# Two input stages: which engine makes the low parts of the normalized input

## The chip, the cores and the metric

The kernel runs on one core of a Trainium2 chip. The metric is the device time of one execution in microseconds (us); lower is better. The core has several engines, each with its own instruction queue: TensorE (PE; its weight loads are listed apart as PEld), VectorE (DVE), ScalarE (ACT), GpSimd (POOL) and SyncE (SP, which here issues DMAs). They meet through semaphores: an instruction adds to one when it ends, and another engine waits for a count.

## What is computed

The program is a stack of two layers of one kind (stack A, 528 tokens with 16 meta tokens) followed by two layers of another (stack B, 512 tokens), on a model width of 1024. Each layer has a mixer and a feed-forward part. The change touches only the first step of each mixer: a normalization and the product with the input weights.

```python
def rms_norm(x, g):                       # stack B has the same as _rmsnorm
    y = xf * lax.rsqrt(jnp.mean(xf * xf, axis=-1, keepdims=True) + RMS_EPS)
    return (y * g.astype(jnp.float32)).astype(x.dtype)
...
u = rms_norm(h, pre_g)                    # stack A, mixer
z = jnp.einsum("bld,de->ble", u, w_in)
...
h = _rmsnorm(x, norm_attn[layer])         # stack B, mixer
proj = h @ w_in[layer]
```

## The kernel before

All products are made from float32 numbers that are split in two: a high part, rounded to the form that TensorE multiplies fast (F32R), and a low part, the rest. Of the four partial products three are made, so every operand of a matmul needs both parts: `product` (lines 161 to 164) multiplies high by high, high by low and low by high.

The input stages are `in_stage_a` (stack A) and `project_stage_b` (stack B), each run once per layer, so the two layers of each give four runs. Features lie on the 128 partitions, tokens along the row; the 1024 features are KD = 8 parts k of 128. Weights come through a ring of two slots in SBUF, loaded by SP; a slot holds two lots, and a lot is the weights of 128 output features for all eight parts. For each lot ScalarE rounds the high part (`weight_high`, line 145; line 2198 in stage B) and VectorE subtracts it for the low part (`weight_low`, line 152). TensorE then runs over the eight parts of the lot and adds up in PSUM: six matmuls of 264 columns per part in stage A, three of 512 in stage B.

At the start of each input stage the normalized input must be made, while TensorE waits. For each part k:

- VectorE scales: `scaled_h[k] = h[k] * gain[k] * rstd` (line 1420 in A, 2255 in B), and signals `shaped`.
- ScalarE rounds this to `u_hi[k]` (line 1324 in A, 2209 in B), and signals `shaped_high`.
- The low part is `u_lo[k] = scaled_h[k] - u_hi[k]`. For even k VectorE makes it (line 1425 in A, 2260 in B) and signals `shaped_low[0]`; for odd k GpSimd makes it (line 1521 in A, 2282 in B) and signals `shaped_low[1]`.
- In lot 0, TensorE waits ahead of part k for `shaped_low[k % 2]`.

VectorE's order is written out: the scaling of part k, then, two steps behind, the low part of an even part; the low part of weight lot 0 after the second scaling, that of lot 1 behind all of this. ScalarE's order is the high part of lot 0, the eight roundings, the high part of lot 1. TensorE can't begin lot 1 before its low part is there. In stage B four small matmuls (line 2170, they turn a bias block) stand between lots 0 and 1. Behind its subtractions GpSimd fills tiles with constants (lines 1524 to 1528 in A; 2284 and 2292 in B); those of line 2292 write on the tile `v_tm`, which holds `scaled_h` until then, and so wait for all eight low parts. In stage A `scaled_h` lies in the tile `arena_a`.

Of the kernel before, what the change touches and what calls it, by code (L numbers as in the profile page):

```python
# [22 lines left out]
F32 = mybir.dt.float32  # L23
F32R = mybir.dt.float32r
ALU = mybir.AluOpType
# [5 lines left out]
KD = D // P  # L31
# [40 lines left out]
def pass_waits(eng, S):  # L72


    eng.sem_inc(S["passed"], 1)
# [72 lines left out]
def weight_low(nc, dve, W, layer, buf, slot, at, n, part):  # L148


    dve.wait_ge(W["w_hi"].sem, W["w_hi"].at(layer, part))
    nc.vector.tensor_tensor(W["lo"][:, buf, 0:n], W["tiles"][:, slot, at:at + n], W["hi"][:, buf, 0:n].bitcast(F32),  # L152
                            ALU.subtract).then_inc(W["w_lo"].sem, 1)
# [1019 lines left out]
def in_stage_a(nc, S, G, W, layer, A, M, h):  # L1173
# [4 lines left out]
    u_hi, u_lo = M["u"]  # L1178
# [26 lines left out]
    shaped, shaped_high, shaped_low = S["in_scaled"], S["in_high"], S["in_low"]  # L1205
    scaled_h = S["scratch"]
    with nc.Block() as block:
        @block.sync
        def _(sp):
            full = W["full"]  # L1210
            sp.dma_start(M["cols"], A["cols_a"][layer]).then_inc(S["cols_in"].sem, 16)
            for j in range(12):

                sp.wait_ge(w_lo.sem, w_lo.at(layer, 2 * j + 2 if j < 5 else QK + 2 * (j - 5)))
                src = A["win"][layer, j + 2] if j < 10 else A["wout"][layer, j - 10]
                sp.dma_start(W["tiles"][:, j % 2, :], src).then_inc(full[j % 2], 16)
# [165 lines left out]
        def _(dve):  # L1382
# [10 lines left out]
            def low(p, it=0):  # L1393
                weight_low(nc, dve, W, layer, p % 2, slot_of(p) % 2, half_of(p) * LOT, LOT, it * 4 + (p + 1))
# [23 lines left out]
            for k in range(KD + 2):  # L1418
                if k < KD:
                    nc.vector.scalar_tensor_tensor(out=scaled_h[:, k, :], in0=h[:, k, :], scalar=gain[:, k:k + 1],  # L1420
                                                   in1=S["rstd"][:, :], op0=ALU.mult, op1=ALU.mult).then_inc(shaped.sem, 1)
                if k >= 2 and k % 2 == 0:

                    dve.wait_ge(shaped_high.sem, shaped_high.at(layer, k - 1))
                    nc.vector.tensor_tensor(u_lo[:, k - 2, :], scaled_h[:, k - 2, :], u_hi[:, k - 2, :].bitcast(F32),  # L1425
                                            ALU.subtract).then_inc(shaped_low[0].sem, 1)
                if k == 1:
                    low(0)
            low(1)
# [84 lines left out]
        @block.gpsimd  # L1514
        def _(pool):
            for w in M["u_wide"]:
                nc.gpsimd.memset(w[:, KD * TA:KD * TA + P].bitcast(F32), 0.0)
            for k in range(1, KD, 2):

                pool.wait_ge(shaped_high.sem, shaped_high.at(layer, k + 1))  # L1520
                nc.gpsimd.tensor_tensor(u_lo[:, k, :], scaled_h[:, k, :], u_hi[:, k, :].bitcast(F32),
                                        ALU.subtract).then_inc(shaped_low[1].sem, 1)
            for pair_ones in range(4):
                nc.gpsimd.memset(M["v"][:, :, pair_ones, DH:2 * DH], 1.0)
            nc.gpsimd.memset(S["ones"][:, :], 1.0)
            nc.gpsimd.memset(f_rows[:, :].bitcast(F32), 0.0).then_inc(S["f_cleared"].sem, 1)
            for w in M["qk"]:
                nc.gpsimd.memset(w[:, 8 * TA:8 * TA + P].bitcast(F32), 0.0)
# [570 lines left out]
def project_stage_b(nc, S, G, W, layer, A, M, h):  # L2099
# [5 lines left out]
    u_hi, u_lo = M["u"]  # L2105
# [12 lines left out]
    def lot_of(p):  # L2118

        width = n if p < FM else QUARTER * V_WIDTHS[(p - FM) // 4]  # L2120
        return p % 2, p // 2 % 2, p % 2 * width, width

    gain, gain_in, scaled_h = G["pre_gain"], G["gain_in"], S["scratch"]
    shaped, shaped_high, shaped_low = S["pj_scaled"], S["pj_rounded"], S["pj_rest"]
    with nc.Block() as block:
        @block.sync
        def _(sp):
            sp.dma_start(M["cols"], A["cols_b"][layer]).then_inc(S["cols_in"].sem, 16)
            for hd in range(HEADS_B):
                src = bass.AP(G["far_rows"].tensor, hd * FAR_LEN, [[CMP_STRIDE, CMP_PAD], [1, TB]])  # L2130
                sp.dma_start(M["far_shifted"][CMP_PAD * hd:CMP_PAD * (hd + 1), :], src).then_inc(S["far_in"].sem, 16)
            sp.dma_start(M["fixed_staged"], A["fixed_b"]).then_inc(S["fixed_in"].sem, 16)
            for js in range(2, 14):

                sp.wait_ge(w_lo.sem, w_lo.at(layer, 2 * (js - 1)))
                if js < 8 or js >= 12:
                    src = A["win_b"][layer, js] if js < 8 else A["wcmp"][layer, js - 12]
                else:
                    src = A["wv_b"][layer, js - 8][:, 0:2 * QUARTER * V_WIDTHS[(js - 8) // 2]]
                sp.dma_start(W["tiles"][:, js % 2, 0:src.shape[-1]], src).then_inc(W["full"][js % 2], 16)  # L2140

            sp.wait_ge(M["consts_in"], 32)
# [104 lines left out]
        @block.vector  # L2247
        def _(dve):
            def low(p):
                weight_low(nc, dve, W, layer, *lot_of(p), p + 1)  # L2250

            dve.wait_ge(gain_in.sem, gain_in.at(layer, DEPTH + 1))
            for k in range(KD + 2):
                if k < KD:
                    nc.vector.scalar_tensor_tensor(out=scaled_h[:, k, :], in0=h[:, k, :], scalar=gain[:, k:k + 1],
                                                   in1=S["rstd"], op0=ALU.mult, op1=ALU.mult).then_inc(shaped.sem, 1)
                if k >= 2 and k % 2 == 0:

                    dve.wait_ge(shaped_high.sem, shaped_high.at(layer, k - 1))
                    nc.vector.tensor_tensor(u_lo[:, k - 2, :], scaled_h[:, k - 2, :], u_hi[:, k - 2, :].bitcast(F32),  # L2260
                                            ALU.subtract).then_inc(shaped_low[0].sem, 1)
                if k == 1:
                    low(0)
            low(1)
            dve.wait_ge(S["cols_in"].sem, S["cols_in"].at(layer, 1))
            for p in range(LOTS - 2):
                low(p + 2)
                if p in L_SPLIT:
                    at = L_SPLIT.index(p)

                    dve.wait_ge(high_out.sem, high_out.at(layer, p + 1))
                    scale = DH ** -0.5 if p in L_QUERY else (DH // 2) ** -0.5 if p in L_HALF_QUERY else 1.0
                    nc.vector.scalar_tensor_tensor(out=fm_lo[:, at, :], in0=ps[:, p % 4, :], scalar=scale,
                                                   in1=fm_hi[:, at, :].bitcast(F32), op0=ALU.mult,
                                                   op1=ALU.subtract).then_inc(low_out.sem, 1)

        @block.gpsimd
        def _(pool):
            for k in range(1, KD, 2):

                pool.wait_ge(shaped_high.sem, shaped_high.at(layer, k + 1))
                nc.gpsimd.tensor_tensor(u_lo[:, k, :], scaled_h[:, k, :], u_hi[:, k, :].bitcast(F32),
                                        ALU.subtract).then_inc(shaped_low[1].sem, 1)
            nc.gpsimd.memset(M["cbias"][:, :, :, N_CMP:CMP_PAD], -NEG)

            for r in range(2):
                pool.wait_ge(shaped_low[r].sem, shaped_low[r].at(layer, KD // 2))
            pass_waits(pool, S)
            for at, n_pairs in ((V_MB, 2), (V_DF, 2), (V_SLC, 1), (V_WIN, 1)):
                groups = v[:, :, at:at + 192 * n_pairs].rearrange("p j (n g d) -> p j n g d", n=n_pairs, g=3)  # L2290
                for n_ in range(n_pairs):
                    nc.gpsimd.memset(groups[:, :, n_, 1, :], 1.0)
# [1286 lines left out]
```

## Time and profile before

| | |
|---|---|
| median of 3 runs | 3012.17 us (3007.57 to 3020.57) |
| the profiled execution | 3011.93 us |
| its span in the trace | 3010.2 us |
| TensorE matmuls | 2837.0 us busy (94%) |
| VectorE | 1429.2 us (47%) |
| ScalarE | 1061.7 us (35%) |
| GpSimd | 244.9 us (8%) |
| start of the four input stages (VectorE's first scaling) | 27.12, 762.68, 1500.36 and 2254.45 us |

Busy time is the time in which an engine carries out instructions. Waits are put down to the engine and line that let the waiting engine go on. Starts are in us from the beginning of the span. TensorE's granted clock is 1.00 at 2.4 GHz and 0.50 at 1.2 GHz.

### The profile page before, as it was taken

To read this page: it belongs to the slowest core of one execution; us is meant where nothing else is said; L and a number is where in the kernel's file an instruction comes from. 1 tells how busy PE (TensorE), PEld (TensorE's weight loads), DVE (VectorE), ACT (ScalarE), POOL (GpSimd) and SP (SyncE) were. 2 spreads that over 40 slices of the span, in tenths; PEclk is the share of its full clock that TensorE was granted. 3 is DMA by queue.
4 is the path that set the end of the run, shared out by engine and by line. 5 is a ranking of instruction groups with operands and counts; after the bars stand their busy time and mean duration, and the time that the engine had idled before them with its cause. 6 is when DMAs were issued, how large, how long until landed. Compare 5 with 4: busy or idle time off the path is not lost. (4 is left out here: it accounts for less than half of the span.)

```text
span 3010.2 us, 45331 instructions
## 1 busy us (share of the span) xinstructions
PE 2837.0 (94%) x18010; PEld 2418.0 (80%) x18010; DVE 1429.2 (47%) x2279; ACT 1061.7 (35%) x1478; POOL 244.9 (8%) x222
## 2 busy tenths in 40 slices
PE   7999899999898989999899889999999988999998
PEld 6986899999897789999787546788877754678886
DVE  3643477742663267772333553433423355443342
ACT  3244433322334443332233333432323333342232
POOL 1001300001100120001100022000010002200001
PEclk9988999999998999999999888999999988999999
DMA  3200322222220132222232001222222200122223
GB/s 124 97 29 15 133 84 85 92 89 84 76 84 15 43 120 85 96 75 99 87 131 102 29 1 43 84 98 98 98 90 97 106 29 1 54 85 92 94 96 112
DMA packets 44780, 236.98 MB, mean 79 GB/s; under 512 B 4894, under 2 KB 14750, under 8 KB 21872
## 3 DMA queue, kind: packets, MB, share of 16 engines
q1 hardware_dynamic: 34976, 222.09, 20.9%
q10 hardware_dynamic: 9680, 13.17, 1.3%
q8 instruction: 86, 1.41, 0.2%
q14 instruction: 38, 0.31, 0.0%
HBM read 233.09 MB, written 11.59 MB: 81 GB/s over the span
## 5 line engine op out<-in xcount | busy, mean ns | idle before, releaser
L161 PE MATMUL psum<-u_up_a_hi,w_a_hi 128*128 128x264 f32 x1408 | 378.5, 289 | 16.8 <-DVE u_up_a_lo L1883 15.8
L162 PE MATMUL psum<-u_up_a_lo,w_a_hi 128*128 128x264 f32 x1408 | 374.6, 286 | 0.0
L152 DVE TENSOR_TENSOR w_mlp_b_lo<-ring,w_mlp_b_hi 128x1024 fp32r<-128x1024 f32 x128 | 156.9, 1226 | 331.0 <-ACT w_mlp_b_hi L145 331.0
L152 DVE TENSOR_TENSOR w_a_lo<-ring,w_a_hi 128x1024 fp32r<-128x1024 f32 (+1 forms) x154 | 187.6, 1219 | 213.3 <-ACT w_a_hi L145 210.8
L164 PE MATMUL psum<-u_up_a_hi,w_a_lo 128*128 128x264 f32 x1408 | 286.8, 285 | 0.0
L161 PEld LDWEIGHTS psum<-u_up_a_hi,w_a_hi 128*128 128x128 f32 x1408 | 266.1, 189 | 23.9 <-issue 14.6
L145 ACT ACTIVATE w_a_hi<-ring 128x1024 fp32r<-128x1024 f32 (+1 forms) x154 | 161.4, 1049 | 298.2 <-PE psum L164 296.9
L162 PEld LDWEIGHTS psum<-u_up_a_lo,w_a_hi 128*128 128x128 f32 x1408 | 265.8, 189 | 0.4
L145 ACT ACTIVATE w_mlp_b_hi<-ring 128x1024 fp32r<-128x1024 f32 x128 | 135.6, 1060 | 301.4 <-PE psum L164 300.8
L164 PEld LDWEIGHTS psum<-u_up_a_hi,w_a_lo 128*128 128x128 f32 x1408 | 220.4, 189 | 0.0
L161 PE MATMUL psum<-u_up_b_hi,w_mlp_b_hi 128*128 128x512 f32 x512 | 201.0, 393 | 9.7 <-DVE u_up_b_lo L494 9.7
L162 PE MATMUL psum<-u_up_b_lo,w_mlp_b_hi 128*128 128x512 f32 x512 | 200.4, 391 | 0.0
L164 PE MATMUL psum<-u_up_b_hi,w_mlp_b_lo 128*128 128x512 f32 x512 | 200.4, 391 | 0.0
L161 PE MATMUL psum<-hid_b_hi,w_mlp_b_hi 128*128 128x512 f32 x512 | 199.3, 389 | 0.0
L164 PE MATMUL psum<-hid_b_hi,w_mlp_b_lo 128*128 128x512 f32 x512 | 199.2, 389 | 0.0
L162 PE MATMUL psum<-hid_b_lo,w_mlp_b_hi 128*128 128x512 f32 x512 | 199.2, 389 | 0.0
L161 PE MATMUL psum<-u_in_a_hi,w_a_hi 128*128 128x264 f32 x608 | 166.3, 293 | 23.6 <-DVE u_in_a_lo L1425 15.0
L162 PE MATMUL psum<-hid_a_lo,u_up_a_hi 128*128 128x264 f32 x660 | 173.9, 284 | 0.0
L161 PE MATMUL psum<-hid_a_hi,u_up_a_hi 128*128 128x264 f32 x660 | 173.3, 283 | 0.0
L162 PE MATMUL psum<-u_in_a_lo,w_a_hi 128*128 128x264 f32 x608 | 165.1, 291 | 0.0
L1857 DVE SCALAR_TENSOR_TENSOR y_a<-y_a,cols_a 128x528 f32<-128x528 f32 x176 | 135.3, 769 | 25.5 <-DVE y_a L1852 7.3
L161 PEld LDWEIGHTS psum<-u_in_a_hi,w_a_hi 128*128 128x128 f32 x608 | 118.2, 194 | 26.5 <-issue 23.2
(457 smaller groups left out, 6372.4 us busy)
## 6 DMA issues: line engine op xcount, KB each, us to landing
ring<-in_wup SPq DMA_DIRECT2D x44, 1024.0 KB, 4.9
ring<-in_wup_b SPq DMA_DIRECT2D x32, 1024.0 KB, 4.8
ring<-in_wdown_b SPq DMA_DIRECT2D x32, 1024.0 KB, 4.8
ring<-in_win SPq DMA_DIRECT2D x22, 1024.0 KB, 4.9
ring<-in_wdown SPq DMA_DIRECT2D x32, 704.0 KB, 4.1
ring<-in_win_b SPq DMA_DIRECT2D x12, 1024.0 KB, 4.8
near_copies<-near_rows ACTq DMA_DIRECT2D x2, 4608.0 KB
ring<-in_wout SPq DMA_DIRECT2D x8, 1024.0 KB, 4.9
```

The lines of the kernel that those rows point to most:

```text
L145: nc.scalar.activation(W["hi"][:, buf, 0:n], W["tiles"][:, slot, at:at + n], ACT.Copy).then_inc(W["w_hi"].sem, 1)
L152: nc.vector.tensor_tensor(W["lo"][:, buf, 0:n], W["tiles"][:, slot, at:at + n], W["hi"][:, buf, 0:n].bitcast(F32), ALU.subtract).then_inc( ...
L161: nc.tensor.matmul(out[c], a_hi, b_hi, start=start, stop=False)
L162: nc.tensor.matmul(out[c], a_hi, b_lo, start=False, stop=False)
L164: mm = nc.tensor.matmul(out[c], a_lo, b_hi, start=False, stop=stop)
L1857: nc.vector.scalar_tensor_tensor(out=cv[:, j, :], in0=z_pad[:, j, tap:tap + TA], scalar=wcol[tap], in1=cv[:, j, :], op0=ALU.mult, op1=ALU. ...
```

## The change

In both stages VectorE now makes the low part of every k, two steps behind the scaling, and signals `shaped_low[k % 2]`, so that TensorE's waits stay as they are. GpSimd's loop over the odd parts is taken out. Its fills stay, and come ahead of where they stood by what was taken out.

```diff
@@ in_stage_a, VectorE; the same edit in project_stage_b
-                if k >= 2 and k % 2 == 0:
+                if k >= 2:
                     dve.wait_ge(shaped_high.sem, shaped_high.at(layer, k - 1))
                     nc.vector.tensor_tensor(u_lo[:, k - 2, :], scaled_h[:, k - 2, :], u_hi[:, k - 2, :].bitcast(F32),
-                                            ALU.subtract).then_inc(shaped_low[0].sem, 1)
+                                            ALU.subtract).then_inc(shaped_low[k % 2].sem, 1)
                 if k == 1:
                     low(0)
             low(1)
@@ in_stage_a, GpSimd; the same loop goes in project_stage_b
-            for k in range(1, KD, 2):
-
-                pool.wait_ge(shaped_high.sem, shaped_high.at(layer, k + 1))
-                nc.gpsimd.tensor_tensor(u_lo[:, k, :], scaled_h[:, k, :], u_hi[:, k, :].bitcast(F32),
-                                        ALU.subtract).then_inc(shaped_low[1].sem, 1)
```

What VectorE does at the end of the loop in stage A, before the change (`arena_a` on the left is the scaled input, `w_a_lo` the low part of a weight lot; the last line is that of lots 1 to 4):

```order
L1420 SCALAR_TENSOR_TENSOR arena_a<-h,pre_gain,rstd 128x528 x2
L1425 TENSOR_TENSOR u_in_a_lo<-arena_a,u_in_a_hi 128x528
L1420 SCALAR_TENSOR_TENSOR arena_a<-h,pre_gain,rstd 128x528
L1425 TENSOR_TENSOR u_in_a_lo<-arena_a,u_in_a_hi 128x528
L152 TENSOR_TENSOR w_a_lo<-ring,w_a_hi 128x1024 x4
```

The same place on VectorE after the change:

```order
L1420 SCALAR_TENSOR_TENSOR arena_a<-h,pre_gain,rstd 128x528
L1425 TENSOR_TENSOR u_in_a_lo<-arena_a,u_in_a_hi 128x528
L1420 SCALAR_TENSOR_TENSOR arena_a<-h,pre_gain,rstd 128x528
L1425 TENSOR_TENSOR u_in_a_lo<-arena_a,u_in_a_hi 128x528 x3
L152 TENSOR_TENSOR w_a_lo<-ring,w_a_hi 128x1024 x4
```

Scalings and low parts now alternate one by one, and three low parts stand in a row behind the last scaling, ahead of lot 1's low part; before, one did.

GpSimd's queue at the start of stage A, before the change:

```order
L1517 MEMSET u_in_a_hi 128x128
L1517 MEMSET u_in_a_lo 128x128
L1521 ISA
L1521 TENSOR_TENSOR u_in_a_lo<-arena_a,u_in_a_hi 128x528 x4
L1524 MEMSET arena_a 128x5x64 x4
L1525 MEMSET ones_or_total 8x528
L1526 MEMSET f_rows 128x528
```

The same queue after the change, where these lines have other numbers because lines above them were taken out:

```order
L1517 MEMSET u_in_a_hi 128x128
L1517 MEMSET u_in_a_lo 128x128
L1519 MEMSET arena_a 128x5x64 x4
L1520 MEMSET ones_or_total 8x528
L1521 MEMSET f_rows 128x528
```

The fills now follow each other from the start of the stage, with no wait ahead of them.

## Rows read from the trace of the kernel before

**Rows 1.** The page, part 1: busy us (share of the span) xinstructions, TensorE.

```profile
PE 2837.0 (94%) x18010; PEld 2418.0 (80%) x18010; DVE 1429.2 (47%) x2279; ACT 1061.7 (35%) x1478; POOL 244.9 (8%) x222
```

**Rows 2.** TensorE's waits: who waited <- for whom: us in total, times, longest.

```profile
...
PE psum L161 <- DVE u_in_b_lo L2260: 15.3, 3, 8.5
PE psum L161 <- DVE u_in_a_lo L1425: 15.0, 3, 7.9
...
PE psum L1150 <- DMA fwd<-in_onehot_fwd: 7.0, 1, 7.0
...
PE psum L161 <- POOL u_in_a_lo L1521: 1.1, 3, 0.5
...
```

**Rows 3.** Stretches: length, each engine's busy us, PEclk (granted clock), DMA share, GB/s.

```profile
32.20:36.00 3.80, 3.80 (x17) 3.80 (x18) 3.80 (x5) 1.51 (x3) 1.72 (x1) 0.50 0.00 0
36.30:42.00 5.70, 4.79 (x32) 3.73 (x30) 4.60 (x5) 2.36 (x4) 4.18 (x6) 1.00 0.00 0
42.00:190.00 148.00, 143.40 (x1136) 141.63 (x1136) 88.38 (x114) 49.64 (x75) 1.32 (x5) 0.99 0.25 86
...
1505.40:1510.60 5.20, 5.20 (x12) 4.07 (x13) 5.20 (x7) 2.53 (x4) 2.69 (x2) 0.50 1.03 346
...
```

**Rows 4.** Timeline of VectorE, stage A, layer 0: start, us, instruction [idle before <-releaser].

```profile
27.80 0.76 DVE L1420 SCALAR_TENSOR_TENSOR arena_a<-h,pre_gain,rstd 128x528 f32<-128x528 f32 x1
28.47 1.22 DVE L152 TENSOR_TENSOR w_a_lo<-ring,w_a_hi 128x1024 fp32r<-128x1024 f32 x1
29.61 1.80 DVE L1420 SCALAR_TENSOR_TENSOR arena_a<-h,pre_gain,rstd 128x528 f32<-128x528 f32 x1
31.33 0.69 DVE L1425 TENSOR_TENSOR u_in_a_lo<-arena_a,u_in_a_hi 128x528 fp32r<-128x528 f32 x1
31.95 1.44 DVE L1420 SCALAR_TENSOR_TENSOR arena_a<-h,pre_gain,rstd 128x528 f32<-128x528 f32 x2
...
40.44 1.50 DVE L152 TENSOR_TENSOR w_a_lo<-ring,w_a_hi 128x1024 fp32r<-128x1024 f32 x1 [1.04 <-ACT w_a_hi L145]
...
```

**Rows 5.** Timeline of GpSimd, the same stretch.

```profile
29.34 1.51 POOL L1521 TENSOR_TENSOR u_in_a_lo<-arena_a,u_in_a_hi 128x528 fp32r<-128x528 f32 x1 [2.09 <-ACT u_in_a_hi L1324]
...
39.54 1.32 POOL L1521 TENSOR_TENSOR u_in_a_lo<-arena_a,u_in_a_hi 128x528 fp32r<-128x528 f32 x1 [1.32 <-ACT u_in_a_hi L1324]
40.79 1.29 POOL L1524 MEMSET arena_a<- 128x320 f32 x4
...
```

**Rows 6.** Timeline of ScalarE, the same stretch: last rounding, high part of lot 1.

```profile
38.81 0.65 ACT L1324 ACTIVATE u_in_a_hi<-arena_a 128x528 fp32r<-128x528 f32 x1 [1.71 <-DVE arena_a L1420]
39.36 1.04 ACT L145 ACTIVATE w_a_hi<-ring 128x1024 fp32r<-128x1024 f32 x1
...
```

**Rows 7.** Timeline of TensorE: first matmuls of parts 0, 2, 7 and lot 1.

```profile
32.17 0.56 PE L161 MATMUL psum<-u_in_a_hi,w_a_hi 128*128 128x264 f32 x1 [7.88 <-DVE u_in_a_lo L1425]
...
34.95 0.42 PE L161 MATMUL psum<-u_in_a_hi,w_a_hi 128*128 128x264 f32 x1
...
40.92 0.39 PE L161 MATMUL psum<-u_in_a_hi,w_a_hi 128*128 128x264 f32 x1 [0.47 <-POOL u_in_a_lo L1521]
...
42.00 0.39 PE L161 MATMUL psum<-u_in_a_hi,w_a_hi 128*128 128x264 f32 x1
...
```

**Rows 8.** Timeline of VectorE, stage B, layer 0: from its third scaling on.

```profile
1502.83 1.78 DVE L2255 SCALAR_TENSOR_TENSOR v_tm<-h,pre_gain,rstd 128x512 f32<-128x512 f32 x1
1504.54 0.68 DVE L2260 TENSOR_TENSOR u_in_b_lo<-v_tm,u_in_b_hi 128x512 fp32r<-128x512 f32 x1
1505.14 1.40 DVE L2255 SCALAR_TENSOR_TENSOR v_tm<-h,pre_gain,rstd 128x512 f32<-128x512 f32 x2
...
```

**Rows 9.** Timeline of TensorE, stage B: part 7 of lot 0, start of lot 1.

```profile
1513.92 0.50 PE L161 MATMUL psum<-u_in_b_hi,w_in_b_hi 128*128 128x512 f32 x1 [0.48 <-POOL u_in_b_lo L2282]
...
1515.54 0.47 PE L161 MATMUL psum<-u_in_b_hi,w_in_b_hi 128*128 128x512 f32 x1
...
```

More of the change, by code:

```diff
@@ L2256, in _ @@
                                                    in1=S["rstd"], op0=ALU.mult, op1=ALU.mult).then_inc(shaped.sem, 1)
-                if k >= 2 and k % 2 == 0:
+                if k >= 2:
                     dve.wait_ge(shaped_high.sem, shaped_high.at(layer, k - 1))
                     nc.vector.tensor_tensor(u_lo[:, k - 2, :], scaled_h[:, k - 2, :], u_hi[:, k - 2, :].bitcast(F32),
-                                            ALU.subtract).then_inc(shaped_low[0].sem, 1)
+                                            ALU.subtract).then_inc(shaped_low[k % 2].sem, 1)
                 if k == 1:
@@ L2278, in _ @@
         def _(pool):
[L2279 to L2283, printed above, removed]
             nc.gpsimd.memset(M["cbias"][:, :, :, N_CMP:CMP_PAD], -NEG)
```

## The prediction

> **What bounds the kernel now.** I read the page's engine shares first: TensorE is busy for 94% of the span [rows 1], so a time is won only where TensorE stands still. The list of TensorE's waits comes next. Among its longest entries are the two input stages, where it waits for low parts of the normalized input: those that VectorE makes (15.0 and 15.3 us in three waits each) and, for less, those that GpSimd makes (1.1 us in stage A) [rows 2]. The same list names a DMA once, at the very start of the program, so past that point no transfer holds TensorE [rows 2]. The first wait of each stage is mostly the normalization ahead of it, which the change leaves alone; what the change can move lies between the first matmul and the start of lot 1. After that point TensorE is busy for 143.4 of 148 us in the first stage [rows 3], so I take it that what lot 1 gains, the stage gains.
>
> There are four such stretches: two layers of in_stage_a, two of project_stage_b. I walk through the first of each; in the second layer the same instructions have the same lengths to 0.03 us.
>
> **Where the stretch loses time.** VectorE's third scaling, from 29.61, takes 1.80 us; the one in front of it took 0.76 [rows 4]. GpSimd's subtraction runs from 29.34 to 30.85 [rows 5], and the slow scaling ends 0.56 us after that end, as if it had begun only then. The same holds for three scalings in the stage, and for the low part of weight lot 1: 1.50 us from 40.44 against 1.22 for lot 0 [rows 4], ending 1.08 after GpSimd's last subtraction (39.54 to 40.86) [rows 5]. So each of GpSimd's four subtractions holds up VectorE: 3 x 1.04 + 0.28 = 3.4 us per stage. Through ScalarE, which rounds only what has been scaled, the stretch also puts off the high part of lot 1 (39.36 to 40.40, 0.55 after the last rounding began) [rows 6], and VectorE idles 1.04 us for it [rows 4]. Lot 1 starts at 42.00, as soon as its low part is there [rows 7].
>
> **The change, part by part.** *VectorE gets four subtractions more per stage.* One is 0.69 us long and the next instruction begins 0.62 after it (31.33 to 31.95) [rows 4]: 4 x 0.62 = 2.5 us, all on the path, since in this stretch nothing hides VectorE. In stage B it is 4 x 0.60 = 2.4 (1504.54 to 1505.14) [rows 8]. *It loses the stretching and the idle time*, 3.4 + 1.0 = 4.4. The balance is about 2 us per stage; the order of the instructions gives it more closely.
>
> Stage A: everything up to 29.61 is as before. From there a scaling each 0.67 (27.80 to 28.47 [rows 4]) and a subtraction each 0.62 make 1.29 per part. The subtraction of part 0 starts at 30.28, that of part 5 at 36.73; parts 6 and 7 follow without scalings at 37.35 and 37.97, the last done at 38.66. The last scaling starts at 36.06 and ends at 36.82, ScalarE rounds it and begins lot 1's high part 0.6 us later, done by 38.5; VectorE is free at 38.59, so the wait for ScalarE disappears. Low part of lot 1: 38.59 to 39.81. TensorE needs 0.06 more (41.94 to 42.00 before): lot 1 at 39.87 in place of 42.00, **2.1 us**. TensorE itself is ready: part 7 came at 40.92 and was through before 42.00 [rows 7], 1.08 at the most; from 38.72 that is 39.80.
>
> Stage B: the scaling at 1502.83 (1.78 us) is the first stretched one [rows 8]. From there 0.66 + 0.60 = 1.26 per part (two scalings from 1505.14 last 1.40 together [rows 8]): part 0 starts at 1503.49, part 7 at 1510.99, done 1511.67. TensorE takes it up 0.05 later; from there to lot 1, over the last part and the turning matmuls, it took 1513.92 to 1515.54 = 1.62 [rows 9]. Lot 1 at 1513.34 in place of 1515.54: 2.2 us. The low part of lot 1 is there by 1512.8.
>
> *The clock.* The granted clock is 0.50 (1.2 GHz) for the first 3.8 us of matmuls in the one stage and 5.2 in the other, then 1.00 (2.4 GHz) [rows 3]. Two parts took 32.17 to 34.95 at the low clock, 1.39 each [rows 7]: close to VectorE's new pace of 1.29. TensorE would start 0.15 after part 0's subtraction, as before (32.02 to 32.17), so at 31.1, and as much earlier in B; if the low stretch is as long as before, four parts run in it and the fifth, at the full clock, makes up the lag. If it ends about a microsecond later, stage B comes out at about 1.6 in place of 2.2, as it has the turning matmuls behind part 7; stage A at about 1.9. The far bound is the whole of lot 0 at the low clock: 31.1 + 8 x 1.39 = 42.2, nothing gained. I take 2.1 for A and 2.0 for B, near the rows of before, because both starts look alike on either side: TensorE idle for 7 us and then fed part by part.
>
> *GpSimd's memsets move up.* In stage A they ran behind the last subtraction; now the first four (1.29 us) and the rest stand right at the start of the stage, beside VectorE's first scalings. Before, they ran from 40.79 to 42.08 [rows 5], beside lot 1's low part, which ended 1.08 after the subtraction had gone, less than the 1.22 of the undisturbed one [rows 4]. So I cost them at nothing. The Trainium skill, SBUF — State Buffer, "Who interferes with whom", says that a VectorE instruction with two SBUF inputs contends with a GpSimd instruction that reads SBUF and not with one that only writes it; the trace agrees on both, with 1.80 against 0.76 us beside the subtraction and 1.08 beside the memsets. In stage B GpSimd's one small memset moves up, and those on the tile that held the scaled input still wait for all eight low parts; nobody waits for them there.
>
> *Queues.* GpSimd's waits for ScalarE go; VectorE waits in their place, but each rounding is done 0.6 us after its scaling and VectorE spends 1.29 in between. SP's weight load is issued once lots 0 and 1 have their low parts and so about 2 us earlier, two lots ahead of its use.
>
> Sum: 2 x 2.1 + 2 x 2.0 = 8.2 us. The profiled execution took 3011.93 (span 3010.2), 0.2 under the median of 3012.17; off the median that is **3004.0 us**.
>
> **The rivals.** *VectorE becomes the bound.* It is the engine on the path, and if the stretching is not GpSimd's doing (cause unknown, recurring at the same scalings), it keeps 3.4 us and adds 2.5. In stage A lot 1's low part then starts 2.5 - 1.1 = 1.4 later, in stage B lot 1 comes about 0.8 later: 2 x 1.4 + 2 x 0.8 = 4.4, so 3016.6, slower than before. It decides from the point where less than 1.4 of the 3.4 us goes away. Against it: all three scalings end 0.56 after a GpSimd subtraction, while those with none beside them take 0.76. The Trainium skill, Perfetto Trace Analysis, "Optimizing Scalar/DVE Operations", points that way when it says that with VectorE saturated, handing work to another engine, even GpSimd, may make sense; by that rule the added 2.5 would count in full, and the stretched rows above speak against it. 6%.
>
> *The clock holds lot 0 back.* Low through most of the lot: 0 to 1 us per stage, 3008 to 3012. It needs a low stretch of over 7 us where the rows show 3.8 and 5.2. 8%.
>
> *The gain is given back later in the stage*, by ScalarE or VectorE work that doesn't move with lot 1: 3012. For it: VectorE has 88.4 us of work in the following 148 [rows 3]. Against it: that work is released by TensorE's lots and starts earlier with them, and no wait for a DMA is listed there. 9%.
>
> *The memsets block VectorE at its new place*: 1.29 for the four shown and about as much again for the others, some 2.7 in stage A alone; A turns into a loss of 0.6 each and B keeps its 4.0: 3012.2 - 4.0 + 1.2 = 3009.4. 3%.
>
> **How the numbers follow.** Forecast (7 to 9 us off, 3003 to 3005) 72%, rivals 26%, 2% for anything else. The runs of before lie from 4.6 below to 8.4 above their median, so the forecast's measured median may stand anywhere from about 2999 to 3012; the clock and give-back rivals lie up to 3012.2. I let a microsecond be on either side: 2998 to 3013, leaving out most of the first rival. About 0.5%, 15 us, is what a measurement of this kernel can tell from no change; all cases lie inside it. Faster by more (under 2997) 4%, mere scatter; slower by more (over 3027) 3%; within it 93%.
>
> **What would show it.** No scaling of the two input stages over 0.8 us; eight subtractions per stage at 0.68 to 0.69, the last three back to back in the order; no idle time of VectorE ahead of lot 1's low part; lot 1 about 10.3 us after VectorE's third scaling begins (42.00 - 29.61 = 12.4 before) in A and 10.5 (12.7 before) in B; the 143 us after it unchanged. Wrong if scalings of 1.8 us stay, if the clock stays at 0.50 past 7 us, or if lot 1 moves and the stage's end doesn't.

## The result, and the profile after the change

| | before | changed |
|---|---|---|
| median of 22 runs each, us | 3009.18 (3002.53 to 3020.57) | 3001.36 (2983.94 to 3008.61) |
| ratio of the two, 95% interval | | 0.9959 [0.9948, 0.997] |
| profiled execution, us | 3011.93 | 2987.49 |
| its span, and its mean granted clock | 3010.2, 0.954 | 2985.7, 0.959 |

The ratio is worth 3009.18 x 0.0041 = 12.3 us, with an interval of 9.0 to 15.6. The two medians alone are 7.8 us apart and the means of the same runs (3010.7 and 2999.1) 11.6. The forecast was 8.2 us and 3004.0. So the time lies in the range that was given, but the kernel is faster by more than the comparison is uncertain, where 93% had been put on a difference that can't be told.

Page part 1 of the changed kernel, which answers to [rows 1], shows TensorE with the same 18,010 matmuls and GpSimd with 16 instructions less, VectorE with 16 more:

```profile
PE 2818.6 (94%) x18010; PEld 2408.1 (81%) x18010; DVE 1424.8 (48%) x2295; ACT 1061.7 (36%) x1478; POOL 220.6 (7%) x206
```

VectorE does 16 subtractions more and is yet busy for 4.4 us less (1429.2 before). TensorE's waits, as in [rows 2]:

```profile
PE psum L161 <- DVE u_in_b_lo L2255: 14.1, 4, 7.8
...
PE psum L161 <- DVE u_in_a_lo L1425: 13.6, 5, 6.8
```

The waits for GpSimd's low parts are gone and the longest wait of each stage is shorter: 6.8 for 7.9 us, 7.8 for 8.5. Now VectorE in stage A, layer 0, as in [rows 4]:

```profile
27.87 0.76 DVE L1420 SCALAR_TENSOR_TENSOR arena_a<-h,pre_gain,rstd 128x528 f32<-128x528 f32 x1
28.55 1.22 DVE L152 TENSOR_TENSOR w_a_lo<-ring,w_a_hi 128x1024 fp32r<-128x1024 f32 x1
29.69 0.77 DVE L1420 SCALAR_TENSOR_TENSOR arena_a<-h,pre_gain,rstd 128x528 f32<-128x528 f32 x1
30.37 0.70 DVE L1425 TENSOR_TENSOR u_in_a_lo<-arena_a,u_in_a_hi 128x528 fp32r<-128x528 f32 x1
...
36.18 0.76 DVE L1420 SCALAR_TENSOR_TENSOR arena_a<-h,pre_gain,rstd 128x528 f32<-128x528 f32 x1
36.86 1.94 DVE L1425 TENSOR_TENSOR u_in_a_lo<-arena_a,u_in_a_hi 128x528 fp32r<-128x528 f32 x3
38.71 1.22 DVE L152 TENSOR_TENSOR w_a_lo<-ring,w_a_hi 128x1024 fp32r<-128x1024 f32 x1
```

The third scaling takes 0.77 where it took 1.80. The low part of weight lot 1 follows without idle time, 1.22 us long where it was 1.50. The same holds for every stage: the view of one source line gives least, median and greatest ns of the 16 scalings of stage A and of the 16 of stage B, before (first fence) and after (second):

```profile
L1420 DVE SCALAR_TENSOR_TENSOR arena_a<-h,pre_gain,rstd x16: 754/762/1822, 27.1 to 772.5; 128x528 f32<-128x528 f32 x16
L2255 DVE SCALAR_TENSOR_TENSOR v_tm<-h,pre_gain,rstd x16: 737/748/1787, 1500.4 to 2264.1; 128x512 f32<-128x512 f32 x16
```

```profile
L1420 DVE SCALAR_TENSOR_TENSOR arena_a<-h,pre_gain,rstd x16: 758/761/765, 27.2 to 764.6; 128x528 f32<-128x528 f32 x16
L2250 DVE SCALAR_TENSOR_TENSOR v_tm<-h,pre_gain,rstd x16: 741/744/752, 1484.8 to 2241.6; 128x512 f32<-128x512 f32 x16
```

GpSimd, as in [rows 5], has its memsets right beside the first scalings, which stay at 0.76:

```profile
27.26 1.27 POOL L1519 MEMSET arena_a<- 128x320 f32 x4
28.47 0.53 POOL L1520 MEMSET ones_or_total<- 8x528 f32 x1
28.95 0.53 POOL L1521 MEMSET f_rows<- 128x528 f32 x1
```

TensorE, as in [rows 7] and, for stage B, [rows 9]; the rows are the first matmul of part 0 and of lot 1 in stage A, then in stage B the turning matmuls and the first of lot 1:

```profile
31.22 0.56 PE L161 MATMUL psum<-u_in_a_hi,w_a_hi 128*128 128x264 f32 x1 [6.85 <-DVE u_in_a_lo L1425]
...
39.99 0.39 PE L161 MATMUL psum<-u_in_a_hi,w_a_hi 128*128 128x264 f32 x1
...
1497.14 1.05 PE L2165 MATMUL psum<-turn_blocks,plain 128*128 128x128 f32 x8
1497.95 0.48 PE L161 MATMUL psum<-u_in_b_hi,w_in_b_hi 128*128 128x512 f32 x1
```

Lot 1 of stage A begins 10.30 us after the start of VectorE's third scaling (29.69); before, it was 12.39. The stretches of [rows 3] for the changed kernel, the low-clock one of stage A, the rest of lot 0, the following 148 us, and the low-clock one of stage B:

```profile
31.10:35.80 4.70, 4.58 (x21) 4.61 (x22) 4.70 (x8) 2.09 (x5) 0.00 (x0) 0.50 0.00 0
36.00:40.00 4.00, 3.71 (x29) 3.29 (x27) 3.93 (x6) 1.91 (x3) 0.00 (x0) 1.00 0.02 4
40.00:188.00 148.00, 143.52 (x1137) 141.75 (x1136) 88.38 (x114) 49.51 (x75) 0.00 (x0) 0.99 0.25 86
...
1488.70:1493.10 4.40, 4.37 (x10) 3.27 (x11) 4.40 (x8) 1.91 (x4) 0.00 (x0) 0.50 1.05 352
```

In stage A, layer 0, the clock (1.2 GHz at 0.50, 2.4 at 1.00) rises 4.6 us after the first matmul, 0.6 later than before, and TensorE still has lot 0 through when VectorE is done with it: 3.71 busy of 4.00 us.

One measure serves for the rest: the **stretch** of an input stage, from the start of its first scaling to the first matmul of lot 1. Stage A layers 0 and 1, then B:

| us | A 0 | A 1 | B 0 | B 1 | sum |
|---|---|---|---|---|---|
| before | 14.88 | 14.89 | 15.18 | 15.14 | 60.09 |
| changed | 12.80 | 12.79 | 13.18 | 13.17 | 51.94 |
| gain | 2.08 | 2.10 | 2.00 | 1.97 | 8.15 |

The forecast was 2.1, 2.1, 2.0 and 2.0. So 8.15 us of the gain have their place. Of the 12.3 measured, some 4 have not, and the two profiled executions are 24.4 us apart. The experiments had to explain these two differences, beside the cause of the 8.15.

### The profile page after: what moved, and what is told of

It reads as the page before. It is cut to its first block and busy times, and to the rows that moved or that the text cites. A ratio compares the mean times of both kernels' runs of the same rounds, so it can differ in the third digit from the quotient of the medians.

```text
span 2985.7 us, 45331 instructions
## 1 busy us (share of the span) xinstructions
PE 2818.6 (94%) x18010; PEld 2408.1 (81%) x18010; DVE 1424.8 (48%) x2295; ACT 1061.7 (36%) x1478; POOL 220.6 (7%) x206
## 3 DMA queue, kind: packets, MB, share of 16 engines
q10 hardware_dynamic: 9680, 13.17, 1.3%
```

## The experiments

Each was run beside the kernel before on the same chip.

**One stage at a time.** a_only has the change in `in_stage_a` alone, b_only in `project_stage_b` alone; both_again is the changed kernel once more.

a_only against the kernel before (b_only has the same lines in `project_stage_b` instead):

```diff
-                if k >= 2 and k % 2 == 0:
+                if k >= 2:
...
-                                            ALU.subtract).then_inc(shaped_low[0].sem, 1)
+                                            ALU.subtract).then_inc(shaped_low[k % 2].sem, 1)
...
-            for k in range(1, KD, 2):
-
-                pool.wait_ge(shaped_high.sem, shaped_high.at(layer, k + 1))
-                nc.gpsimd.tensor_tensor(u_lo[:, k, :], scaled_h[:, k, :], u_hi[:, k, :].bitcast(F32),
-                                        ALU.subtract).then_inc(shaped_low[1].sem, 1)
```

> The change in stack A's input stage alone; stack B keeps GpSimd's subtractions. If the gain is GpSimd's hold on VectorE given back stage by stage: lot 1 begins 12.8 us after the first scaling in both A stages (14.9 before), 15.2 in both B stages as before, so 4.2 us less work on the path; the time moves by that plus or minus what the granted clock does elsewhere in the run. If the gain came from one stack alone (rival): nothing, or the whole 8 us. At an equal mean clock the time lies 4 us under the kernel before.

> The change in stack B's input stage alone. First theory: lot 1 begins 13.2 us after the first scaling in both B stages (15.2 before), 14.9 in both A stages as before, 4.0 us less on the path. Rival (the gain sits in stack A): lot 1 in B moves and the time doesn't.

> The changed kernel once more, to tell what of the measured 7.8 us (medians) or 12 us (ratio 0.9959) is its own. First theory: the four stages give 2.1 + 2.1 + 2.0 + 2.0 = 8.2 us at an equal clock, and whatever is beyond that follows the mean granted clock of the single run: over more runs of both kernels the difference of the means draws towards 8. Rival: the shift of the later work also lets the clock stay up more, as a rule; the difference of the means stays at 11 to 12 us, with a higher mean clock than the kernel before.

a_only: ratio 0.9996 [0.9984, 1.0008], mean 3007.9 of 12 runs. b_only: 0.9989 [0.9974, 1.0003], mean 3006.1 of 12. both_again: 0.9950 [0.9936, 0.9964], mean 2995.3 of 11. Kernel before in these runs: mean 3010.1 of 34. In the traces each stage has the whole of its gain and none of the other's: a_only has stretches of 12.79, 12.79, 15.11 and 15.15, b_only of 14.88, 14.89, 13.17 and 13.20. The means say something else: a_only lies 2.3 us under the kernel before, b_only 4.1, and both changes together 14.9; and neither half alone can be told from no change by its ratio. Either the two halves help each other or something in the runs moves that the stretches don't hold.

**Is it GpSimd's reading?** dummy_read is the changed kernel with a subtraction that nobody needs put where GpSimd's subtractions were in stage A; dummy_write has a memset of some 0.8 us there, which reads nothing. Stage B stays changed in both.

```diff
+            for k in range(1, KD, 2):
+                pool.wait_ge(shaped_high.sem, shaped_high.at(layer, k + 1))
+                nc.gpsimd.tensor_tensor(M["junk"][:, k // 2, :], h[:, k, :], h[:, k, :], ALU.subtract)
             for pair_ones in range(4):
...
```

In dummy_write the third line is this one, and a row of `junk` is 800 elements long in place of 528:

```diff
+                nc.gpsimd.memset(M["junk"][:, k // 2, :], 0.0)
```

> The changed kernel, and in stack A's input stage GpSimd does a subtraction of its own (h minus h into a tile that nobody reads) where it made the odd low parts, so four per stage; VectorE still makes all low parts. If GpSimd's reading subtraction is what holds VectorE: scalings or low parts of 1.5 to 1.8 us come back, 3 to 4 us per A stage, lot 1 about 16 us after the first scaling (12.8 in the changed kernel, 14.9 before), so 6 to 7 us more than the changed kernel, about the time before or up to 2 us under it. If the stretching had another cause (rival), all VectorE rows stay at 0.76 and 0.70 and the time is that of the changed kernel.

> As dummy_read, but what GpSimd does at the four places of each A stage is a fill of 800 elements a row, which reads nothing. If only a GpSimd instruction that reads SBUF holds VectorE: every scaling stays at 0.76 us and every low part at 0.70, and lot 1 begins 12.8 us after the first scaling as in the changed kernel. If any GpSimd work holds it (rival): rows of 1 us and more beside the fills, lot 1 at 15 us or later.

VectorE in dummy_read, the four rows that have a GpSimd subtraction beside them (the last is three instructions):

```profile
29.70 1.57 DVE L1420 SCALAR_TENSOR_TENSOR arena_a<-h,pre_gain,rstd 128x528 f32<-128x528 f32 x1
...
34.41 1.57 DVE L1420 SCALAR_TENSOR_TENSOR arena_a<-h,pre_gain,rstd 128x528 f32<-128x528 f32 x1
...
37.20 1.57 DVE L1425 TENSOR_TENSOR u_in_a_lo<-arena_a,u_in_a_hi 128x528 fp32r<-128x528 f32 x1
...
39.37 2.80 DVE L1425 TENSOR_TENSOR u_in_a_lo<-arena_a,u_in_a_hi 128x528 fp32r<-128x528 f32 x3
```

GpSimd in the same kernel, the first two of its four:

```profile
29.43 1.28 POOL L1520 TENSOR_TENSOR junk<-h 128x528 f32<-128x528 f32 x1 [2.09 <-ACT u_in_a_hi L1324]
33.33 2.09 POOL L1520 TENSOR_TENSOR junk<-h 128x528 f32<-128x528 f32 x1 [2.62 <-ACT u_in_a_hi L1324]
```

GpSimd's first ends at 30.71 and VectorE's scaling at 31.27; the second at 35.42, and VectorE's at 35.98: 0.56 behind it both times, the figure seen in [rows 4] and [rows 5]. Four such holds lengthen stage A's stretches from 12.8 to 16.52 and 16.22. With memsets in the same places (rows of VectorE, then of GpSimd, in dummy_write) nothing is held:

```profile
29.79 0.77 DVE L1420 SCALAR_TENSOR_TENSOR arena_a<-h,pre_gain,rstd 128x528 f32<-128x528 f32 x1
32.39 0.76 DVE L1420 SCALAR_TENSOR_TENSOR arena_a<-h,pre_gain,rstd 128x528 f32<-128x528 f32 x1
```

```profile
29.50 0.77 POOL L1520 MEMSET junk<- 128x800 f32 x1 [2.07 <-ACT u_in_a_hi L1324]
32.59 0.77 POOL L1520 MEMSET junk<- 128x800 f32 x1 [2.32 <-ACT u_in_a_hi L1324]
```

and the stretches are 12.79 and 12.79. So it is GpSimd's reading that holds VectorE up, and not that GpSimd works beside it. This is what the Trainium skill, SBUF — State Buffer, "Who interferes with whom", states, and both runs agree. The time of dummy_read is the odd thing: ratio 0.9969 [0.9956, 0.9982], mean 3001.2 of 12, 8.9 us below the kernel before although its stretches add up to 59.11, a microsecond less than before's 60.09, and it was expected at the time before or up to 2 us under it. (dummy_write has a single time, 3005.28, which decides nothing; its rows do.)

**Does time taken from the path come back one for one?** If what lies between the stretches reacts to when they end, a small delay must move the time by more or less than itself. delay_1, delay_2 and delay_4 are the changed kernel with 1, 2 and 4 fills on VectorE ahead of stage A's first scaling, in both layers.

```diff
+            for r in range(N):
+                nc.vector.memset(M["junk"][:, r, :], 0.0)   # 128 x 800
```

> The changed kernel with one VectorE fill of 800 elements a row (about 0.7 us by the rows of shorter fills) ahead of the first scaling in each of the two A stages: the stages start later by that and nothing else changes. If the time followed the path alone: 1.4 us above the changed kernel, and the time outside the four stretches unchanged in the mean. If the granted clock outside the stretches depends on where the later work falls: the mean differs from that by several us either way, and the mean granted clock with it.

> The same with two fills, about 1.4 us per A stage. By the path alone 2.8 us above the changed kernel and 1.4 above delay_1; by the other theory off from that by several us, not in proportion to the delay.

> The same with four fills, about 2.8 us per A stage. By the path alone 5.6 us above the changed kernel. By the other theory it may come out level with the changed kernel or 10 us above it, with the granted clock to match: what the delay adds on the path and what the clock gives or takes are told apart by the trace.

delay_1: ratio 0.9953 [0.9936, 0.997], mean 2999.3 of 11; delay_2: 0.9964 [0.9949, 0.9978], mean 3002.0 of 12; delay_4: 0.9977 [0.9953, 1.0], mean 3004.3 of 12. Four fills on the trace, 0.8 us each where 0.7 was expected:

```profile
28.31 3.25 DVE L1419 MEMSET junk<- 128x800 f32 x4
31.47 1.32 DVE L1422 SCALAR_TENSOR_TENSOR arena_a<-h,pre_gain,rstd 128x528 f32<-128x528 f32 x2
```

By the rows the path gets 1.0, 2.7 and 6.1 us longer. The means lie 1.5, 4.1 and 6.4 us above that of all runs of the changed kernel (2997.8). Such a mean has a standard error of 1.2 to 3.2 us; within that, a microsecond of path is a microsecond of time. No jump or give-back shows.

**Is it the pace of lot 0, or the start of lot 1?** held keeps every low part on VectorE, but puts the start of lot 1 back to where it was before with a reduction that nobody needs, in both stages and layers.

```diff
+                nc.vector.tensor_reduce(M["junk"][:, 0:1], h[:, 0:4, 0:490], mybir.AxisListType.XY, ALU.add)
                 low(1)
```

> The changed kernel, with one VectorE reduction of 1960 elements a row (about 2.0 us; its result is not used) ahead of lot 1's low part in all four stages, so that lot 1 begins where it did before the change (about 14.9 after the first scaling in A, 15.2 in B) while the eight parts are made as in the changed kernel. If the whole gain is lot 1's earlier start and what follows from the shift: the mean of the kernel before, 3010 to 3011. Rival, that part of the gain (the 5 us beyond the four stretches' 8.2) is due to the even pace of lot 0 itself, by the clock that it leaves behind: about 3005 to 3006.

The reduction stands on VectorE ahead of lot 1's low part:

```profile
39.35 2.18 DVE L1429 TENSOR_REDUCE junk<-h 128x1 f32<-128x1960 f32 x1
```

Stage A's stretches are 14.89 and 14.89, B's 14.63 and 14.64: sum 59.05, 1.0 below before. The ratio is 1.0016 [0.9998, 1.0034], the mean 3014.8 of 12. So a quicker lot 0 by itself brings nothing; the gain is in lot 1's start. That it is 3.7 above the kernel before (3011.1 over all 125 runs) has a place in the trace. The next 65 us of stage B, before and in held, columns as in [rows 3]:

```profile
1515.54:1580.34 64.80, 64.80 (x289) 53.65 (x288) 19.51 (x20) 19.92 (x26) 0.35 (x2) 1.00 0.29 102
```

```profile
1504.14:1570.74 66.60, 66.60 (x285) 53.65 (x286) 19.52 (x20) 18.52 (x25) 0.00 (x0) 1.00 0.28 100
```

The same lots at the full clock take 1.8 us longer in held. Matmuls of 512 columns follow each other at 0.233 in place of 0.227 us over the whole stage, some 2.9 us per layer. What differs there, beside the reduction, is a tile of 8 elements per partition that is allocated ahead of the stage's weight tiles and so moves them in memory; that this is the cause was argued and not tried.

**The scatter itself.** both_third is the changed kernel again, before_again the kernel before.

> The changed kernel a third time. If the part beyond the four stretches' 8.2 us (so far 5 us, with a standard error of 1.4) is scatter of the granted clock: the difference of the means to the kernel before falls to 8 to 10 us here. If it is the kernel's own: 12 to 14 us again.

> The kernel before, timed against itself: both theories expect a ratio of 1.000, and how far it lies off tells what two samples of the same program differ by. Its trace is a second sample of where the clock is low: the four stretches 14.9, 14.9, 15.2 and 15.2 us again, and the time that matmuls lose at the low clock outside them anywhere between the 38 and 58 us of the traces so far.

both_third: ratio 0.9955 [0.9937, 0.9972], mean 2997.9 of 12; before_again: 1.0000 [0.9985, 1.0016], mean 3011.6 of 12. Beside its own runs of the kernel before, the mean of the changed kernel lies 11.6 us lower in the result, 14.9 in both_again and 13.4 in both_third; by the expectation for both_third that is the kernel's own and not scatter. Over all executions the kernel before has a mean of 3011.1 +- 0.4 (125 runs) and the changed one of 2997.8 +- 1.0 (45): 13.3 +- 1.1 apart (standard errors), more than four standard errors above the 8.15 of the stretches. What lets two executions of one kernel differ is seen where the same matmuls are laid side by side. First the two executions of the kernel before, that of the result and that of before_again: the attention of stack A's layer 0 and the feed-forward of layer 1.

```profile
194.45:348.30 153.85, 138.61 (x981) 110.85 (x982) 49.94 (x126) 61.23 (x110) 28.38 (x19) 0.85 0.13 43
...
1093.89:1330.30 236.41, 235.49 (x1902) 233.41 (x1901) 175.77 (x234) 93.14 (x101) 0.00 (x0) 1.00 0.25 87
```

```profile
195.09:342.47 147.38, 132.09 (x982) 105.79 (x982) 49.98 (x126) 61.31 (x110) 28.42 (x19) 0.91 0.13 45
...
1083.42:1319.90 236.48, 235.45 (x1902) 233.33 (x1901) 175.81 (x234) 93.16 (x101) 0.00 (x0) 1.00 0.26 88
```

And two of the changed kernel, that of the result and both_third: the attention and the feed-forward of stack A's layer 1.

```profile
915.36:1051.13 135.77, 126.05 (x961) 100.51 (x960) 41.99 (x128) 57.90 (x107) 22.29 (x22) 0.92 0.10 32
...
1078.86:1314.18 235.32, 235.11 (x1902) 233.28 (x1901) 175.88 (x234) 93.18 (x101) 0.00 (x0) 1.00 0.26 88
```

```profile
914.51:1060.10 145.59, 135.91 (x962) 107.24 (x961) 42.02 (x128) 57.96 (x107) 22.29 (x22) 0.85 0.09 30
...
1087.79:1323.18 235.39, 235.08 (x1903) 233.25 (x1902) 175.97 (x234) 93.18 (x101) 0.00 (x0) 1.00 0.26 88
```

The attention of layer 0 takes 153.85 us at a granted clock of 0.85 and 147.38 at 0.91, with one and the same kernel; that of layer 1 takes 135.77 at 0.92 and 145.59 at 0.85, again with one kernel. One attention stage thus differs between executions by nearly as much as the whole change brings. The feed-forward, at 1.00 throughout, takes 236.4 to 236.5 in both executions of before and 235.3 to 235.4 in both of the changed kernel. It is 235.3 to 235.4 in all ten traces whose stage A was changed and 236.5 in b_only's. So 1.1 us more are gained with the change of stage A.

Time goes with the mean clock. In the 22 runs of the changed kernel in the result, 0.950 went with 3008.6 and 0.960 with 2983.9 us, 2.5 us per thousandth, and a straight line leaves 0.7 us (1.3 over all 45 runs, 3.0 in dummy_read). The table reads each kernel's own line at a clock of 0.954, with a 95% interval. "Path" is what the stretches (and the fills) give against before, less 1.1 where stage A was changed; for held 5.8 (2 x 2.9) are added.

| kernel | mean, us | mean clock | at 0.954 | against before | path |
|---|---|---|---|---|---|
| before | 3011.1 | 0.9536 | 3010.0 +- 0.4 | | |
| changed | 2997.8 | 0.9547 | 2999.5 +- 0.4 | -10.5 | -9.3 |
| a_only | 3007.9 | 0.9532 | 3005.9 +- 0.7 | -4.1 | -5.4 |
| b_only | 3006.1 | 0.9545 | 3007.6 +- 1.6 | -2.4 | -4.0 |
| dummy_read | 3001.2 | 0.9558 | 3004.9 +- 2.2 | -5.1 | -2.1 |
| delay_1 | 2999.3 | 0.9550 | 3001.2 +- 1.5 | -8.8 | -8.3 |
| delay_2 | 3002.0 | 0.9535 | 3000.9 +- 0.9 | -9.1 | -6.6 |
| delay_4 | 3004.3 | 0.9542 | 3004.7 +- 0.7 | -5.3 | -3.2 |
| held | 3014.8 | 0.9534 | 3013.0 +- 0.7 | +3.0 | +3.7 |

Read so, the halves are no riddle: 4.1 and 2.4 against 10.5 leaves 4.0 in place of the 8.5 that the means left. Path and time agree to 3 us in every row and to 1.6 in five of the eight; dummy_read is the farthest. Of the changed kernel's 13.3 us, 9.3 are path, and the table puts some 2.7 more down to a mean clock that was higher by 0.0011.

That last figure does not stand, as the change itself moves the mean clock inside the stretches. Over the 19 us from 2 us ahead of each first scaling the granted clock is 0.82, 0.73, 0.73 and 0.73 in the trace of before (0.73, 0.73, 0.82 and 0.73 in before_again), and 0.82, 0.82, 0.73 and 0.82 in all three traces of the changed kernel. Worked out from these, the changed kernel has 6.8 us less at the low clock there, which is 6.8 x 0.5 / 3000 = 0.0011 of the mean clock: the whole rise. It brings no time beyond the path, as stage A's stretch is 12.79 us with the low clock ending 3.2 us after the first matmul (changed kernel, layer 1) and with 5.7 (a_only, layer 0). So the changed kernel's row takes too much out, and some 4 of the 13.3 us are left beside the path.

The traces show a place for it. Here is the attention of stack B's layer 0, from the end of the input weights to the first matmul of the feed-forward, in before, a_only, the changed kernel and dummy_read:

```profile
1597.42:1900.31 302.89, 271.70 (x1635) 180.22 (x1634) 142.62 (x376) 109.49 (x182) 43.23 (x39) 0.89 0.12 42
```

```profile
1583.39:1884.99 301.60, 269.97 (x1636) 180.46 (x1634) 143.61 (x376) 109.47 (x182) 43.26 (x39) 0.89 0.12 43
```

```profile
1579.81:1877.94 298.13, 266.50 (x1634) 177.42 (x1634) 142.54 (x376) 109.48 (x182) 43.19 (x39) 0.90 0.12 43
```

```profile
1590.45:1888.54 298.09, 267.64 (x1635) 178.49 (x1634) 142.71 (x376) 109.59 (x182) 43.18 (x39) 0.89 0.12 43
```

The four traces with stage A or B as before (before_again 304.3, b_only 302.9) take 301.6 us or more, the nine with both stages changed 298.5 or less. TensorE's busy time for the same matmuls falls with it (271.70 to 266.50), which speaks for the clock that they run at. Some 5 us here would fit what the halves lack alone and what dummy_read keeps. Why it takes both changes, and whether other executions have it, isn't shown: each run left one trace, and the other three attention stages differ by 5 to 10 us between executions of one kernel.

## Why the prediction was right in its path and wrong on what can be told

- *GpSimd's subtraction holds VectorE up.* Right, in the mechanism and in each size. Its rival, that the stretching stays and VectorE becomes the bound, fell with VectorE's third scaling: 0.77 us. dummy_read put the stretch back and dummy_write did not. The rule on handing work to another engine, which that rival was weighed with, goes on in the same passage (the Trainium skill, Perfetto Trace Analysis, "Optimizing Scalar/DVE Operations") to say that moving work between VectorE and GpSimd might not help; here it cost 1.04 us of VectorE's time to save it 0.62.
- *The four stretches, 8.2 us.* 8.15, each term to within 0.1; stage A for the reason given, stage B in part by luck. There the order of the instructions had given 2.2, and 0.2 was taken off in case the low clock lasts longer. But the stretch is 13.2 us also where the low clock ends 3.2 us after the first matmul (delay_1, layer 1). What the working missed is that TensorE, not VectorE, paces the last parts: it begins parts 5, 6 and 7 at 1494.96, 1495.78 and 1496.46 and the turning matmuls at 1497.14, 0.82, 0.68 and 0.68 us for a part, where VectorE makes three low parts in 1.89. Lot 1 comes 10.7 us after the third scaling, not 10.5.
- *Memsets at nothing.* Right: 0.76 for the scalings beside them.
- *The clock does not hold lot 0 back.* Right in the result. The low clock ended 4.6, 3.2, 4.6 and 4.1 us after the first matmul of the four stages; before, it was 4.0, 5.7, 5.3 and 5.6. So the 0.6 more in the first stage cost nothing. The cost that was named for a low clock a microsecond longer, 0.2 in A, does not show: 5.7 in a_only's first stage goes with 12.79 again. For the 0.6 named in B no trace has such a case.
- *"What lot 1 gains, the stage gains", and nothing behind it moves.* Nothing was given back: the delays came through one for one within their errors, and held took the gain away. But the sum had no term for anything outside the stretches, and 1.1 us came in the feed-forward of stack A's layer 1. From one lot to the next TensorE's matmuls begin 0.3 us apart there in place of 0.4; why is open.
- **The step that failed: "About 0.5%, 15 us, is what a measurement of this kernel can tell from no change", with "mere scatter" for anything faster.** The comparison told a difference to 3.3 us, and over all runs to about 2. A forecast of 8 us was more than twice that. So it should have stood as a gain that will be seen, with a chance as high as that of the forecast itself, and not inside the 93% for no difference. The spread of the three runs shown (13 us) was taken for the uncertainty of a median of many. The runs showed a gain of 12.3 us with an interval of 9.0 to 15.6, and of 13.3 +- 1.1 over all of them. Beside it the sum was 4 to 5 us short: 1.1 in the feed-forward, and 3 to 4 whose cause stays open, with the attention of stack B's layer 0 as the place that the traces point to.

## What to carry to other kernels

Before work is shared out between VectorE and GpSimd, compare the length of VectorE's instructions with and without a reading GpSimd instruction beside them: where one reads 1.80 against 0.76, the help costs more than it takes off. Ask of a forecast gain whether it exceeds the interval of the comparison (here 3 us), not the spread of single runs. Where executions differ through the clock, compare stretches of the same matmuls: a difference of 24 us between two profiles held only 9 of path. Times at the same mean clock mislead where the change itself moves the low clock, as it did here by 0.0011.

## What was not expected of the hardware

- GpSimd's own subtraction took 1.28 us at its shortest and 2.09 with VectorE's instructions about it (dummy_read). That looks like a hold the other way; no run tried it.
- The granted clock of one attention stage differs between executions of one kernel from 0.85 to 0.92, 135.8 to 145.6 us. The mean clock goes with nearly all of the spread of 25 us in the times of the changed kernel in the result (0.7 left).
- With a reduction on VectorE and a tile of 8 elements per partition added, matmuls of 512 columns followed each other at 0.233 instead of 0.227 us, 2.9 us in a stage (held). The cause is not shown.
